# The queries of the sample group: broadcast by matmuls in place of stores and DMA broadcasts

### Which function is being tuned?

```python
h = rms_norm(x, g_norm) @ w_in        # split into branches A, B, M and gates
# A: differential attention, 4 heads, two softmax maps of 64 per head
# B: dilated windows, 3 groups x 4 heads of 64;  M: 256 memory tokens, 4 heads of 64
o = softmax(q @ k.T * d**-0.5 + bias) @ v          # in each branch
p_a = (o_a * silu(za)) @ w_proj_a                  # likewise p_b, p_m
mixed = sigmoid(g0)*p_a + sigmoid(g1)*p_b + sigmoid(g2)*p_m
y = rms_norm(x + mixed @ w_out, g_final)
```

### What was edited?

The rows of the queries are no longer staged, stored to `q_rows` and loaded back. ScalarE and VectorE write them as high part (partitions 0 to 7) and low part (32 to 39) into a tile `qs` of 40 partitions, zeroed once before. For every ring TensorE multiplies a selecting column, repeated 128 times, by `qs`, which puts one token's query on all partitions of a PSUM bank (`bank[2]` or `bank[3]`), and VectorE reads it there. In `sample_values` both tiles t now add up in the same 32 partitions of `pj[1]`, so that `samples_outputs` only transposes; the tile `fold` goes. The diff, without the lines that declare semaphores:

```diff
--- before
+++ after
-    q_rows = nc.dram_tensor("q_rows", [NS, 1536], f32, kind="Internal").ap()
...
-        fold = sb("fold", [128, 32])
...
-        q_all = sb("q_all", [128, 2, 512], f32, early)
+        qs = sb("qs", [40, 1536], f32r, early)
...
-        ov_sa = swork[0:64, 512:1024]
-        ov_sb = swork[64:128, 512:1024]
+        ov_sa = swork[0:32, 512:1024]
+        ov_sb = swork[64:96, 512:1024]
...
-        job(("in", 17), NS, [tok(qaT[:, h, :], 4) for h in range(4)], [(q_rows[:, 0:512], 0, 512)], [])
+        job(("in", 17), NS, [tok(qaT[:, h, :], 4) for h in range(4)], [], [])
         J_QA = len(JOBS)
-        job(("in", 18), NS, [tok(qmT[:, h, :], 4) for h in range(2)], [(q_rows[:, 512:768], 0, 256)], [])
+        job(("in", 18), NS, [tok(qmT[:, h, :], 4) for h in range(2)], [], [])
         J_QM = len(JOBS)
         for g in range(3):
-            job(("in", 8 + 3 * g), NS, [tok(qbT[:, g, h, :], 4) for h in range(2)],
-                [(q_rows[:, 768 + 256 * g:1024 + 256 * g], 0, 256)], [])
+            job(("in", 8 + 3 * g), NS, [tok(qbT[:, g, h, :], 4) for h in range(2)], [], [])
         J_QB = len(JOBS)
+        QS_COLS = {J_QA - 1: 0, J_QM - 1: 512, J_QM: 768, J_QM + 1: 1024, J_QM + 2: 1280}
         J_G = []
...
-            eng.wait_ge(s_stage, J + 1)
+            q = sum(i in QS_COLS for i in range(J + 1))
+            eng.wait_ge(s_stage, J + 1 - q)
+            if q:
+                eng.wait_ge(s_qrow, q)
...
-        Q_LOADS = {"A": 1, "M": 1, "B": 3}
         KR = []
         cum = [0, 0]
         for k, (kind, _) in enumerate(RINGS):
-            cum[k % 2] += 16 * (LOADS[kind] + (Q_LOADS[kind] if k < NK else 0))
+            cum[k % 2] += 16 * LOADS[kind]
...
                 slot = ring[:, k % 2, :, :]
-                if k < NK:
-                    row = q_rows[b:b + 1, :]
-                    for J in range({"A": J_QA, "M": J_QM, "B": J_QM}[kind] - 1, {"A": J_QA, "M": J_QM, "B": J_QB}[kind]):
-                        pool.wait_ge(s_out[J % 2], OUT_AT[J])
-                    if kind == "A":
-                        pool.dma_start(q_all[:, k % 2, :], row[:, 0:512].partition_broadcast(128).rearrange("p a d -> p (a d)")).then_inc(s_kr[k % 2], 16)
-                    elif kind == "M":
-                        pool.dma_start(q_all[:, k % 2, 0:256], row[:, 512:768].partition_broadcast(128).rearrange("p a d -> p (a d)")).then_inc(s_kr[k % 2], 16)
-                    else:
-                        pool.dma_start(q_all[:, k % 2, 0:256], row[:, 768:1024].partition_broadcast(128).rearrange("p a d -> p (a d)")).then_inc(s_kr[k % 2], 16)
-                        pool.dma_start(q_all[0:64, k % 2, 256:512], row[:, 1024:1280].partition_broadcast(64).rearrange("p a d -> p (a d)")).then_inc(s_kr[k % 2], 16)
-                        pool.dma_start(q_all[64:80, k % 2, 256:512], row[:, 1280:1536].partition_broadcast(16).rearrange("p a d -> p (a d)")).then_inc(s_kr[k % 2], 16)
                 if kind == "A":
...
                         elif what == "ring":
-                            continue
+                            broadcast_q(i)
                         elif what == "rstd":
...
                 if h == 0:
-                    pe.wait_ge(s_pick, 1)
                     pe.wait_ge(s_orl, 1)
                 if h >= 2:
                     pe.wait_ge(s_oa, h - 1)
                 dst = (pt_bank, po_bank)[h % 2][:, 0:512]
                 pe.matmul(dst, pick[0:36, h:h + 1].to_broadcast([36, 128]), rsq_split[:, :],
                           start=True, stop=True).then_inc(s_obc, 1)
+
+            def broadcast_q(k):
+
+                kind, b = RINGS[k]
+                wait_staged(pe, {"A": J_QA, "M": J_QM, "B": J_QB}[kind] - 1)
+                if k >= 2:
+                    pe.wait_ge(s_km, k - 1)
+                out = bank[2 + k % 2]
+                one = pick[:, b:b + 1]
+                if kind == "A":
+                    last = pe.matmul(out, one.to_broadcast([40, 128]), qs[:, 0:512], start=True, stop=True)
+                elif kind == "M":
+                    last = pe.matmul(out[:, 0:256], one.to_broadcast([40, 128]), qs[:, 512:768], start=True, stop=True)
+                else:
+                    pe.matmul(out[:, 0:256], one.to_broadcast([40, 128]), qs[:, 768:1024], start=True, stop=True)
+                    pe.matmul(out[0:64, 256:512], one.to_broadcast([40, 64]), qs[:, 1024:1280], start=True, stop=True)
+
+                    last = pe.matmul(out[64:80, 256:512], pick_in[:, b:b + 1].to_broadcast([40, 16]),
+                                     qs[:, 1280:1536].bitcast(f32), start=True, stop=True)
+                last.then_inc(s_qb, 1)
...
                     cols = slice(256 * t + 32 * b, 256 * t + 32 * b + 32)
-                    first, end = b == 0, b == NS - 1
-                    half_a, half_b = slice(32 * t, 32 * t + 32), slice(64 + 32 * t, 96 + 32 * t)
+                    first, end = b == 0 and t == 0, b == NS - 1 and t == 1
                     if kind == "A":
-                        last = pe.matmul(pj[1][half_a, 0:512], own_a[:, cols], slot[:, t, :], start=first, stop=end)
+                        last = pe.matmul(pj[1][0:32, 0:512], own_a[:, cols], slot[:, t, :], start=first, stop=end)
                     elif kind == "M":
-                        last = pe.matmul(pj[1][half_b, 0:256], own_m[:, cols], slot[:, t, 0:256], start=first, stop=end)
+                        last = pe.matmul(pj[1][64:96, 0:256], own_m[:, cols], slot[:, t, 0:256], start=first, stop=end)
                     else:
                         r = 128 if t == 0 else 80
-                        last = pe.matmul(pj[1][half_b, 256:512], own_b[0:r, cols], slot[0:r, t, 0:256],
+                        last = pe.matmul(pj[1][64:96, 256:512], own_b[0:r, cols], slot[0:r, t, 0:256],
                                          start=first, stop=end)
...
                 pe.wait_ge(s_pv, NU)
-                pe.wait_ge(s_fold, 4)
                 for h in range(4):
-                    last = pe.matmul(po_bank[:, 32 * h:32 * h + 32], ov_sa[:, 128 * h:128 * h + 128], fold[0:64, :],
-                                     start=True, stop=True)
+                    last = pe.transpose(po_bank[:, 32 * h:32 * h + 32], ov_sa[:, 128 * h:128 * h + 128], ident[0:32, 0:32])
                 last.then_inc(s_sot, 1)
                 for c in range(4):
-                    last = pe.matmul(pt_bank[:, 32 * c:32 * c + 32], ov_sb[:, 128 * c:128 * c + 128], fold[64:128, :],
-                                     start=True, stop=True)
+                    last = pe.transpose(pt_bank[:, 32 * c:32 * c + 32], ov_sb[:, 128 * c:128 * c + 128],
+                                        ident[64:96, 64:96])
                 last.then_inc(s_sot, 1)
...
+                        act.wait_ge(s_qb, NK)
...
                 w = 128 * len(srcs)
+                if J in QS_COLS:
+                    c = QS_COLS[J]
+                    act.activation(qs[0:NS, c:c + w], bank[J % 2][0:NS, 0:w], ACT.Copy).then_inc(s_qh, 1)
+                    return
                 if J >= 2:
...
             act.wait_ge(s_init, 5)
+            act.activation(qs.rearrange("p (a b) -> p a b", b=64),
+                           pm_a[0:40, :].unsqueeze(1).to_broadcast([40, 24, 64]), ACT.Copy).then_inc(s_qz, 1)
             act.wait_ge(s_const, 16 * 7)
-            act.activation(pick[:, :], pick_in[:, :], ACT.Copy).then_inc(s_pick, 1)
+            act.activation(pick[:, :], pick_in[:, :], ACT.Copy).then_inc(s_qz, 1)
             act.wait_ge(s_lsum, 1)
...
-                        act.wait_ge(s_kd, NK)
+                        act.wait_ge(s_qb, NK)
...
+            def split_q(J):
+
+                c, w = QS_COLS[J], 128 * len(JOBS[J][2])
+                dve.wait_ge(s_qh, J - J_A + 1)
+                dve.tensor_tensor(qs[32:40, c:c + w], bank[J % 2][0:NS, 0:w],
+                                  qs[0:NS, c:c + w].bitcast(f32), ALU.subtract).then_inc(s_qrow, 1)
+
             def sample_scores(k):
                 kind, b = RINGS[k]
                 dve.wait_ge(s_kr[k % 2], KR[k])
+                dve.wait_ge(s_qb, k + 1)
                 if k:
                     dve.wait_ge(s_kd, k)
                 slot = ring[:, k % 2, :, :]
-                q = q_all[:, k % 2, :]
+                q = bank[2 + k % 2]
                 if kind == "A":
...
                     if what == "job":
-                        continue
+                        if i in QS_COLS:
+                            split_q(i)
                     elif what == "ring":
...
-            dve.wait_ge(s_ident, 16)
-            for i in range(4):
-                r = slice(32 * i, 32 * i + 32)
-                dve.tensor_copy(fold[r, :], ident[r, r]).then_inc(s_fold, 1)
...
-            dve.tensor_copy(ov_sa, pj[1][0:64, :]).then_inc(s_sov, 1)
-            dve.tensor_copy(ov_sb, pj[1][64:128, :]).then_inc(s_sov, 1)
+            dve.tensor_copy(ov_sa, pj[1][0:32, :]).then_inc(s_sov, 1)
```

(7 more changed lines are left out.)

### What does the profiler show before the change?

One profiled execution on the slowest core, in us unless ns is written; L12 is line 12 of the kernel. 1 busy time (PEld: TensorE's weight loads), 2 busy tenths in 40 slices (PEclk: granted clock), 3 DMA queues, 4 the chain that ended last, 5 costly groups with the idle time before them and its releaser, 6 DMA issues.

```text
span 657.3 us, 12343 instructions
## 1 busy us (share of the span) xinstructions
PE 618.4 (94%) x5074; PEld 570.1 (87%) x5074; DVE 320.7 (49%) x673; ACT 277.1 (42%) x548; POOL 98.0 (15%) x182
## 2 busy tenths in 40 slices
PE   2899999999899999999999998798999999999996
PEld 1899999887689999999888874498999999999986
DVE  3942112766433857557474545548227145244334
ACT  4944333565454333346555445545232322321222
POOL 3010100000002315667223221201000000000000
PEclk9999999999999999999999998999999999999998
DMA  8663732222045756775421534206323232232103
GB/s 271 223 210 104 262 133 66 65 65 65 1 131 186 211 162 197 235 240 171 144 90 42 175 103 155 96 2 227 129 65 104 90 115 78 88 106 65 33 3 129
DMA packets 58776, 82.74 MB, mean 126 GB/s; under 512 B 4608, under 2 KB 48192, under 8 KB 58464
## 3 DMA queue, kind: packets, MB, share of 16 engines
q1 hardware_dynamic: 49808, 55.58, 25.9%
q0 software_dynamic: 8912, 26.37, 13.2%
HBM read 74.69 MB, written 7.24 MB: 125 GB/s over the span
## 4 chain that ended last, share of the span: by engine, by line
PE 83%; DMA 6%; DVE 4%; ACT 3%; issue 2%; POOL 1%; SPq 0%; POOLq 0%; DVEq 0%; ACTq 0%
PE pj L691 18%; PE pj L692 17%; PE pj L693 17%; DMA out<-stage 3%; PE pj L1025 3%; PE pj L1027 3%; PE pj L1026 3%; PE pt_bank L797 2%; PE po_bank L834 2%; PE ps L691 2%; PE ps L692 2%; PE ps L693 2%; DMA w_raw<-in_w_mem_kv 2%; DVE w_lo L1351 1%; PE ps L751 1%
## 5 line engine op out<-in xcount | busy, mean ns | idle before, releaser
L691 PE MATMUL pj<-xh,w_hi 128*128 128x260 f32 x1024 | 293.5, 287 | 0.0
L692 PE MATMUL pj<-xh,w_lo 128*128 128x260 f32 x1024 | 289.1, 282 | 0.0
L693 PE MATMUL pj<-xl,w_hi 128*128 128x260 f32 x1024 | 288.9, 282 | 0.0
L691 PEld LDWEIGHTS pj<-xh,w_hi 128*128 128x128 f32 x1024 | 192.8, 188 | 7.7 <-issue 5.6
L692 PEld LDWEIGHTS pj<-xh,w_lo 128*128 128x128 f32 x1024 | 192.8, 188 | 0.0
L693 PEld LDWEIGHTS pj<-xl,w_hi 128*128 128x128 f32 x1024 | 192.8, 188 | 0.0
L1351 DVE TENSOR_TENSOR w_lo<-w_raw,w_hi 128x1024 fp32r<-128x1024 f32 x84 | 99.5, 1220 | 176.3 <-ACT w_hi L1052 176.2
L1052 ACT ACTIVATE w_hi<-w_raw 128x1024 fp32r<-128x1024 f32 x84 | 84.5, 1049 | 24.9 <-PE pj L1027 22.7
L1109 ACT ACTIVATE gate<-pj 128x260 f32<-128x260 f32 x48 | 18.5, 386 | 82.6 <-PE pj L693 82.6
L1109 ACT ACTIVATE region<-pj 128x260 f32<-128x260 f32 x44 | 17.0, 386 | 73.1 <-PE pj L693 73.0
L1025 PE MATMUL pj<-w_hi,mixh 128*128 128x256 f32 (+1 forms) x160 | 45.0, 281 | 1.2 <-DVE w_lo L1351 0.8
(11 more groups left out here) (264 smaller groups left out, 892.9 us busy)
## 6 DMA issues: line engine op xcount, KB each, us to landing
w_raw<-in_w_in SPq DMA_DIRECT2D x64, 512.0 KB, 4.3
ring<-in_cache_diff_kv POOLq DMA_DIRECT2D x32, 256.0 KB, 3.5
out<-stage SPq DMA_DIRECT2D x19, 256.0 KB
ring<-in_cache_mem_kv POOLq DMA_DIRECT2D x16, 256.0 KB, 3.8
w_raw<-in_w_out SPq DMA_DIRECT2D x8, 512.0 KB, 4.0
w_raw<-in_w_mem_kv SPq DMA_DIRECT2D x4, 512.0 KB, 10.9
region<-in_x_prompt SPq DMA_DIRECT2D x4, 512.0 KB, 11.3
q_all<-q_rows POOLq DMA_DIRECT2D x8, 256.0 KB, 3.8
```

Of the source, the lines that this page charges most:

```text
L691: pe.matmul(out, wh, mh, start=(i == 0), stop=False)
L692: pe.matmul(out, wl, mh, start=False, stop=False)
L693: last = pe.matmul(out, wh, ml, start=False, stop=(i == n - 1))
```

### What were the times without the change?

| | |
|---|---|
| time, median of 3 runs | 660.65 us (659.01 to 664.39) |
| time of the profiled execution | 659.01 us |
| its span in the profile | 657.3 us |
| TensorE matmul (PE) busy | 618.4 us, 94% |
| TensorE weight load (PEld) busy | 570.1 us, 87% |
| VectorE (DVE) busy | 320.7 us, 49% |
| ScalarE (ACT) busy | 277.1 us, 42% |
| GpSimd (POOL) busy | 98.0 us, 15% |
| DMA | 82.74 MB, mean 126 GB/s |
| chain that ended last, share on PE | 83% |

### What happened to the run time?

Slower: a run takes 3.7% more time than it did.

| | before | after |
|---|---|---|
| time, median (4 runs each) | 661.92 us | 686.22 us (684.44 to 688.15) |
| ratio, 95% interval | | 1.037 (1.031 to 1.043) |
| time of the profiled execution | 659.01 us | 688.02 us |
| its span | 657.3 us | 686.3 us |
| TensorE matmul (PE) busy | 618.4 us, 94% | 651.6 us, 95% |

The change makes the kernel 24 us slower.

A forecast was written before the change was run, and what follows sets the result against it. It took TensorE to set the pace where the change acts: 14 us for broadcasts plus 8 for value tiles (10 less what idle time hides) less 0.5 for transposes, about 21 us, so 682 us, range 671 to 689.

The forecast's parts named there:

- TensorE sets the pace, and relief of the DMA queues is worth nothing: Second chunks, attention B and M: TensorE busy 20.00 and 19.40 of 20 us; relieving DMA queues, GpSimd and staging gains nothing.
- The 24 broadcasts cost 14 us: Query broadcasts added on TensorE: eight A at 0.43 us, eight M at 0.3, eight B at about 1.0, about 14 us.
- The value tiles ran side by side before and would follow each other, 10 us with two or three hidden: Value products of `sample_values`: A ring 0.7 us more, B or M ring 0.3 more; 10 us, idle time hiding two or three.
- The transposes save half a us: Transposes at the end, in `samples_outputs`: they save about half a us.
- No new wait of TensorE on VectorE: At the broadcasts: no new wait should last, as two banks alternate and VectorE has 8 us of 20 free.

### Why was the prediction right, and where its terms were off?

The main cause of the 24 us: the change puts work on TensorE, the engine that the time follows in these stages (busy 20.00 us of 20 in the second chunks, 19.40 in attention B), to relieve DMA queues and GpSimd, which TensorE hardly waited for. It falls into two parts that add up. The broadcasts alone, with the value tiles left apart, cost 15.5 us (676.7 against 661.2); the merged value tiles alone, with the queries still coming by DMA, cost 9.1 us (670.3 against 661.2). Together that is 24.6 us, and the change measured 24.3.

- *TensorE sets the pace, and relief of the DMA queues is worth nothing.* The first half was right. The second was not quite: leaving the query loads out of the kernel before, with all else kept, took 2.7 us off (658.4 against 661.2). TensorE had waited 1.6 us in all for the staging buffer and then waited 0.9; where the rest came from is open. If the saved loads are worth as much in the changed kernel, the broadcasts cost 15.5 + 2.7 = 18.2 us by themselves (their rows give 17.4), and the saved loads gave some of it back.

- *The 24 broadcasts cost 14 us.* This is the term that was most mis-sized: they cost 17 to 18. The prediction took 0.43 us from the start of an existing broadcast to the start of the next matmul. The full price is read from the last matmul ahead to the second behind, less what lies there otherwise: 0.62 us for one of branch A (512 columns), 0.50 for M (256 columns, estimated at 0.3), 1.15 for B (three matmuls, estimated at 1.0). Leaving 22 of the 24 out brought the growth of 24.3 us down to 7.3. Nor was it mostly columns: with the same broadcasts over all 128 rows instead of 40 an A one costs 0.22 us, an M one 0.11 and a B one 0.97, and the growth was 17.9 us, 6.4 less (8.3 between the medians, 7.0 by the rows). Some two fifths of the broadcasts' price was thus for using part of the array's rows between matmuls that use all. An A broadcast of 40 rows that stood beside an older matmul of 36 rows added only 0.23 us, which says the same. The Trainium skill says in "TensorEngine Tiling (Array Packing)", section Key Properties, that changing the tiling mode, and not merely the tile, drains the engine; the 0.40 us that an A or M broadcast loses agree with it, though no run here shows the mode itself.

- *The value tiles ran side by side before and would follow each other, 10 us with two or three hidden.* The mechanism was right, the sizes low. The value products of one token in branch A, four instructions of 512 columns (an A ring), went from 0.99 to 1.83 us (0.84 more, not 0.7), those of 256 columns in B or M from 0.55 to 0.98 (0.43, not 0.3), 13.6 us in all. With the tiles merged alone the time grew by 9.1: the transposes saved about 1.1 us, and waits of TensorE in that stage shrank (for ring loads from 2.9 to 0.8 us, for the gating of outputs from 1.2 to none), which leaves 9.2; its waits for the staging buffer, over the whole kernel, went the other way, from 1.6 to 2.7. The working behind these sizes does not hold: from 0.13 us for 128 columns the prediction put 512 columns at about 0.43 and four at 1.7, where going by columns gives 0.54 and 2.2. Four took 1.83, so that 1.7 came near is luck. That it is a matter of partitions was tested: with B and M tiles at different addresses of the same 32 partitions and nothing accumulated, a B ring still took 0.98 us and the kernel 687.1. The Trainium skill states the rule in "TensorE: Matmul & The Clock Gate", section Why this matters for your kernels: matmuls with few output partitions run concurrently when their outputs lie in distinct groups of 32 PSUM partitions, with 2.38 times for three tiles measured there. The trace agrees: the two tiles here gain 1.83 / 0.99 = 1.85 times.

- *The transposes save half a us.* Low by half a us: from the last matmul of the unit ahead to the second of the unit behind it was 1.91 us with the fold matrix and is 0.81 now, 1.1 us saved.

- *No new wait of TensorE on VectorE.* Right: in the kernel after TensorE's waits hold none for the products that free the banks. VectorE in its turn now waits for broadcasts (16.4 us before the B products, 5.0 before the M ones), where it had waited for loads before (15.9 and 7.1 us).

That the prediction came out so near the time (682 against 686.2) is in part luck. The two sizes that were too low, together some 7 us (17.4 to 18.2 for 14, 13.6 for 10.4), were partly offset by the 0.6 us more of the transposes, by the 2.7 us of the loads that it put at nothing, and by waits: the measured sizes sum to 18.2 + 13.6 - 1.1 - 2.7 = 28.0 us (27.2 with 17.4 for the broadcasts), and 24.3 came, so some three to four were absorbed where it had allowed two or three. It also started from 660.7 us, a median of three runs, where four gave 661.9.

### What carries over to other kernels?

Where one engine is busy without a gap, work moved onto it from queues that it does not wait for was paid almost in full here: look for the stage's busy share, then price the move from the last instruction ahead to the second behind, not from start to start. Small matmuls that write different groups of 32 partitions are worth keeping apart, even when a later step has to add them. It is worth trying to give a short matmul between full ones all 128 rows, if need be with zeros: it adds no columns, and here it brought 6 to 8 us back of 24. The other way, not tried here, is to put the short matmuls that use part of the rows side by side, as the A broadcast of 0.23 us happened to be.

### What did the runs show of the hardware?

A float32r matmul of 512 columns by 40 rows costs 0.62 us between full matmuls and 0.22 with all 128 rows used; of 256 columns 0.50 and 0.11. With 40 rows but straight ahead of a matmul of 36 rows they cost 0.23 and 0.11. The expectation was a saving of 4 us, and it was 6.4 to 8.3: not only the edges went, but also half of the time between the broadcast's start and the next (0.42 to 0.23 us).

Two float32 tiles of 32 output partitions took 0.99 us for 512 columns and 0.55 for 256 in different groups of 32 partitions, and 1.83 and 0.98 in the same group, at different addresses as well (0.98).

The granted clock of TensorE fell to half, 1.2 GHz, for a short stretch in some executions and not in others. In the profiled kernel after:

```profile
346.00:352.80 6.80, 6.80 (x33) 6.51 (x34) 3.03 (x13) 2.83 (x6) 0.00 (x0) 0.52 0.00 0
352.80:356.00 3.20, 3.20 (x24) 2.46 (x24) 1.31 (x6) 0.34 (x1) 0.00 (x0) 1.00 0.00 0
```

Just ahead of it TensorE had run short matmuls at the start of attention B with gaps of 0.64 and 0.45 us. In the run with the value tiles in different columns, whose work up to there is the same, the window from 343 to 351 us shows a granted clock of 1.00. The stretch of 6.8 us costs 3.4; the kernel before had one about half as long near 405 us (granted clock 0.91 from 400 to 420), about 1.7 us. Hence 1.7 us of the difference between the two profiled executions.
